# A solve level's second product as two row halves of the TensorE array, its right operand without the zero blocks

## The edit

R is stored as 256 columns, the upper 64 rows for the even chunks and the lower 64 for the odd ones, so ScalarE copies P in one instruction. The second product becomes eight matmuls with 64 rows of X (all 128 columns) and 64 columns of R; even chunks write to columns 256 to 511 of bank 6, odd chunks to those of bank 7. VectorE's subtraction reads the two banks and is split in two instructions in every level but the last.

```diff
-        R = sb("R", [P, T // 2])
+        R = sb("R", [P, T // 4])
...
+        change = psum[:, 6:8, HALF // 2:HALF]
...
+        def change_out(n, level):
+
+            q, bank = n // 2, change[:, n % 2, :]
+            if level == LEVELS - 1:
+                return bank[:, first(q)]
+            return bank.rearrange("p (d q c i) -> p q c d i", d=2, q=TB // 2, i=1 << level)[:, q]
+
+        def later_blocks(level, src, dst):
+
+            s = 1 << level
+            old = src[:, T // 2:T]
+            if level == LEVELS - 1:
+                return [(dst.rearrange("p (q g r i) -> p q g r i", g=2, r=2, i=s)[:, :, :, 1, :],
+                         old.rearrange("p (q g i) -> p q g i", g=2, i=s),
+                         change.rearrange("p g (q i) -> p q g i", i=s))]
+            c = P // (4 * s)
+            there = dst.rearrange("p (d q g c r i) -> p d q g c r i", d=2, g=2, r=2, i=s, c=c)
+            old = old.rearrange("p (q g c d i) -> p q g c d i", g=2, d=2, i=s, c=c)
+            new = change.rearrange("p g (d q c i) -> p q g c d i", d=2, i=s, c=c)
+            return [(there[:, d, :, :, :, 1, :], old[:, :, :, :, d, :], new[:, :, :, :, d, :]) for d in (0, 1)]
...
-                for q in range(TB // 2):
-                    mm = pe.matmul(dbank[1][:, chunk(q)], X[:, chunk(q)], R[:, chunk(q)], start=True, stop=True)
+                for n in range(TB):
+                    rows_, q = placed(n)
+                    mm = pe.matmul(change_out(n, level), X[rows_, chunk(q)], R[rows_, first(q)], start=True, stop=True)
...
-                for g in (0, 1):
-                    rows_ = placed(g)[0]
-                    last = out(R[rows_, :].rearrange("p (q g i) -> p q g i", g=2, i=P // 2)[:, :, g, :],
-                               dbank[0][rows_, 0:T // 4].rearrange("p (q i) -> p q i", i=P // 2))
-                last.then_inc(delta_act, 1)
+                out(R[:, :], dbank[0][:, 0:T // 4]).then_inc(delta_act, 1)
...
-                change, there = to_next(dbank[1], level, 1, Ys[level % 2])
-                old, _ = to_next(Ys[(level - 1) % 2][:, T // 2:T], level, 1, Ys[level % 2])
-                v.tensor_tensor(there, old, change, ALU.subtract).then_inc(delta_vec, 1)
+                for there, old, new in later_blocks(level, Ys[(level - 1) % 2], Ys[level % 2]):
+                    last = v.tensor_tensor(there, old, new, ALU.subtract)
+                last.then_inc(delta_vec, 1)
...
-                    v.memset(R[:, :], 0.0).then_inc(pads, 1)
```

## What the kernel has to compute

```python
L = jnp.where(strict, jnp.einsum('bhncd,bhnsd->bhncs', k_beta, k) * decay, 0.0)
rhs = jnp.concatenate([v_beta, k_beta * jnp.exp(g)[..., None]], axis=-1)
sol = lax.linalg.triangular_solve(L, rhs, left_side=True, lower=True, unit_diagonal=True)
...
qb = q.reshape(B, H, nb, SB_BLOCK, d).transpose(2, 0, 1, 3, 4)   # stick-breaking attention
...
x = x + mixed @ w_out[l]
u = causal_dwconv(n2 @ ffn_w_up[l], ffn_conv_w[l])
```

## Where the time went without the edit

| what | value |
|---|---|
| time, median of 3 runs | 968.67 us (966.85 to 969.87) |
| the profiled execution, slowest core's span | 965.9 us (cores 943.6 to 965.9) |
| TensorE matmuls busy | 920.1 us, 95% of the span |
| TensorE weight loads busy | 777.2 us, 80% |
| VectorE / ScalarE / GpSimd busy | 58% / 41% / 34% |
| ScalarE, R from PSUM, line 549 | 96 of 64x256, 378 ns each, 36.3 us |
| VectorE, subtraction, line 683 | 48 of 128x512, 686 ns each, 32.9 us |

### Profiler output for the unedited kernel

One profiled execution on the slowest core, in us unless ns is written; L12 is line 12 of the kernel. 1 busy time (PEld: TensorE's weight loads), 2 busy tenths in 40 slices (PEclk: granted clock), 3 DMA queues, 4 the chain that ended last, 5 costly groups with the idle time before them and its releaser, 6 DMA issues. The chain is left out here.

```text
span 965.9 us, 15613 instructions; the slowest of 8 cores (943.6 to 965.9 us)
## 1 busy us (share of the span) xinstructions
PE 920.1 (95%) x6176; PEld 777.2 (80%) x6176; DVE 561.8 (58%) x1071; ACT 400.4 (41%) x927; POOL 329.6 (34%) x249
## 2 busy tenths in 40 slices
PE   5999998998999899989989998999889999999997
PEld 4778877886887788778868877887779899999996
DVE  7673583468258635844682576358433423688886
ACT  7237432743545174417434542744155320322222
POOL 4742441434144214414341433045111100254443
PEclk9799998999999899989999999999989999988888
DMA  8330012103000200121120003000116838787782
GB/s 255 99 105 28 23 46 64 44 23 87 23 22 23 88 23 23 31 79 30 38 88 14 32 22 88 22 23 20 47 20 193 253 111 282 254 287 265 264 279 87
DMA packets 21848, 91.91 MB, mean 95 GB/s; under 512 B 3088, under 2 KB 4368, under 8 KB 16016
## 3 DMA queue, kind: packets, MB, share of 16 engines
q1 hardware_dynamic: 21776, 90.92, 29.4%
HBM read 90.38 MB, written 0.52 MB: 94 GB/s over the span
## 5 line engine op out<-in xcount | busy, mean ns | idle before, releaser
L300 PE MATMUL psum<-n_hi,w_hi 128*128 128x512 f32 x512 | 233.0, 455 | 11.6 <-DVE n_lo L1124 11.6
L300 PE MATMUL psum<-n_hi,w_lo 128*128 128x512 f32 x512 | 207.1, 405 | 0.0
L300 PE MATMUL psum<-n_lo,w_hi 128*128 128x512 f32 x512 | 207.1, 404 | 0.0
L300 PEld LDWEIGHTS psum<-n_hi,w_hi 128*128 128x128 f32 x512 | 100.1, 195 | 25.0 <-issue 9.6
L300 PEld LDWEIGHTS psum<-n_hi,w_lo 128*128 128x128 f32 x512 | 99.4, 194 | 23.9
L247 POOL TENSOR_TENSOR w_lo<-w_raw,w_hi 128x1024 fp32r<-128x1024 f32 x31 | 77.8, 2510 | 108.7 <-ACT w_hi L241 108.7
L300 PEld LDWEIGHTS psum<-n_lo,w_hi 128*128 128x128 f32 x512 | 100.4, 196 | 9.7
L1341 PEld LDWEIGHTS psum<-scratch,ring 128*128 128x128 f32 x704 | 95.2, 217 | 2.1 <-issue 0.5
L1341 PE MATMUL psum<-scratch,ring 128*128 128x130 f32 x704 | 95.5, 302 | 0.4 <-DVE scratch L1485 0.4
L549 ACT ACTIVATE R<-psum 64x256 f32<-64x256 f32 x96 | 36.3, 378 | 134.0 <-PE psum L510 133.4
L267 PE MATMUL psum<-n_own,wo 128*128 128x130 f32 (+1 forms) x640 | 82.9, 279 | 2.2 <-DVE pre_q L339 1.2
(11 more groups left out here) (236 smaller groups left out, 1658.1 us busy)
## 6 DMA issues: line engine op xcount, KB each, us to landing
ring<-w_tail SPq DMA_DIRECT2D x45, 1024.0 KB, 6.6
wo<-w_own SPq DMA_DIRECT2D x40, 512.0 KB, 6.9
w_raw<-w_frame SPq DMA_DIRECT2D x32, 512.0 KB, 3.7
scratch<-x_t SPq DMA_DIRECT2D x16, 256.0 KB, 8.4
x_own<-x_t SPq DMA_DIRECT2D x1, 520.0 KB, 13.6
nfw<-norm_f SPq DMA_DIRECT2D x1, 512.0 KB, 4.7
out<-scratch SPq DMA_DIRECT2D x2, 256.0 KB, 2.1
taps<-ffn_conv SPq DMA_DIRECT2D x1, 66.0 KB, 4.8
```

Of the source, the lines that this page charges most:

```text
L300: mm = pe.matmul(gemm_bank[half], w[U % 2][:, k, :], a[:, k, halves(half)], start=(k == 0 and j == 0), stop=(k == KB - 1 and j == 2))
```

## Forecast, written ahead of the run

The prediction took TensorE to bound the solve levels: the second product would cost 1.08 us per level instead of 0.81, adding 13 us over 48 levels, with nothing counted for ScalarE or VectorE. Forecast 981 us, range 962 to 992.

## Timing with the edit

New time over old: 1.0215, so slower.

The changed kernel takes 990.51 us (median of 4 runs, 989.0 to 991.22) against 968.44 us: a ratio of 1.0215 (95% interval 1.0196 to 1.0235), 22 us slower.

A forecast was written before the change was run, and what follows sets the result against it.

The forecast's parts named there:

- That a pass is bound by its load, not by the columns it moves: Second product: a 128-column load takes about 104 ns, as long as a whole pass, so halving moving columns shortens nothing.
- That the two halves load side by side: Second product: sixteen passes take 0.83 us if row halves load in parallel; otherwise 1.66 us and 53 us more overall.
- The price of switching: Around each level's second product: 0.10 us of late start and some 0.15 us of draining, taken from the column-split first product.
- That ScalarE's saved copy and VectorE's split subtraction count nothing: Solve levels: one R copy fewer saves ScalarE about 0.38 us per level, VectorE's subtraction splits; neither is waited for, so nothing counted.
- its TensorE term: Second product in 48 solve levels: 1.08 us per level instead of 0.81, adding 13 us.
- The rival: Second product: row-half loads as cheap as column-split ones, 0.71 us per level, saving 5 us: 964 us; chance of faster 0.30.

## Review

### Why the kernel became slower, and where the forecast stood

The main cause is that the split product gains nothing, because its passes wait for their weight loads, and pays for entering and leaving the row halves. The change halves the columns that a pass moves and doubles the number of passes, but each pass still loads 128 columns of X. Such loads follow each other 0.112 us apart, on the whole array or in a row half. So eight pairs of passes take as long as the eight passes before them did (0.84 us against 0.78 us from the first start to the last), and the block starts 0.10 us late and ends with 0.20 us, where it was 0.03 us, before the next projection. That is 14 of the 22 us; most of the rest is TensorE's granted clock. The experiments ran on other chips than the first measurement. With the row halves undone and everything else of the change in place, the kernel took 950.8 us against 950.3 for the kernel before; with the split product, 972.1 against 949.8 on a like chip.

**That a pass is bound by its load, not by the columns it moves: right.** The forecast drew this from the difference between a 64-column and a 128-column load in the profile before. The runs show it three ways: eight whole-array passes take 0.81 us with 128, 64 or 2 moving columns; sixteen half-row passes take 1.04 us with 128 weight columns and 0.61 us with 64. The size was near: 104 ns estimated, 112 ns measured. The Trainium skill, "TensorE: Matmul & The Clock Gate", section "LDWEIGHTS (loading the stationary operand)", gives a load as its columns divided by 1.2, in ns, whatever the rows; worked out from that, as an estimate, 107 ns for 128 columns and 53 ns for 64. These traces agree nearly on the columns (loads start 112 ns apart with 128 columns, 58 ns with 64) and on the rows (recorded lengths of 187 ns for a load of 64 rows, 191 ns for 128).

**That the two halves load side by side: right.** The trace shows a load in each half 6 to 7 ns apart. When the four products of one half were issued before those of the other, the block grew from 1.04 to 1.54 us and the time from 972 us, on a like chip, to 996 us in one run.

**The price of switching: right.** The forecast took 0.10 us of late start and 0.15 us of draining from the column-split product of the kernel before. At 43 of the 48 blocks the changed product starts 0.09 to 0.10 us late, and its 1.04 us are eight load intervals of 0.112 us and 0.14 us more. The Trainium skill, "TensorEngine Tiling (Array Packing)", Key Properties, says that a change of the tiling mode drains the engine; the late start agrees, and it is gone when the whole array is used (0.23 us again).

**That ScalarE's saved copy and VectorE's split subtraction count nothing: right.** ScalarE's copy took 18 us less in all and VectorE's subtraction 3 us more; with both and no row halves the ratio was 1.0006 (0.999 to 1.0021).

**The sum: its TensorE term was right, and a term was missing.** Forecast: 48 levels x 0.27 us = 13 us. Measured over the 48 blocks: 14 us. But the kernel lost 22 us, and 990.5 us lies only just inside the range of 962 to 992 us: the range took up what the sum didn't hold. The rest is mostly the granted clock, which the forecast left out as if TensorE's time per level were all. Once in each of seven heads TensorE waits 2.5 us for VectorE's state update, and after it the clock may fall from 2.4 to 1.2 GHz for some microseconds. In the kernel before it kept its level after one or two of the seven, and some falls lasted 3.4 us and not 6.8 us; in the changed kernel it falls after every one, mostly for 6.8 us, and the clock lost between the first and the last second product goes from 18.8 to 25.6 us, worth an estimated 5 to 7 us of time. It isn't special to the row halves: the kernel before with 16 us of ordinary matmuls and transposes added, and no row halves, took 21.8 us longer, with the same 667.1 us between those products and the same 23.9 us of lost clock as the changed kernel on a like chip.

**The rival, that the row-half loads prove as cheap as the column-split ones (964 us): wrong, and shown so.** Cutting the load to 64 columns, which leaves out half of the product, is what it took to bring a block to 0.61 us. The stretch of the solve levels was then 5.7 us shorter than with the row halves undone, near the 5 us that the rival promised, but the whole kernel took 948.9 us against 950.3 for the kernel before, a ratio of 0.9984 (0.9962 to 1.0005).

What stays open: why the fall after the wait is skipped or shorter in some heads of the kernel before. The traces show that it is, and that in two different kernels with 14 and 16 us more TensorE work no core skips one; but length alone doesn't decide it, for with the products of one half issued before the other's, where the heads are longer still, seven cores fell after every wait and one after none. Some 1 to 3 us of the 22 are assigned to nothing. And on the chips of the experiments the kernel before was not profiled, so there the split of the 22 us rests on the traces of the first chip and on the run with the row halves undone.

### What to carry to other kernels

Splitting a product by rows to skip zero blocks pays only if the passes are bound by the columns they move; compare the pass's interval with that of a product that moves very few columns under the same load. If the two are equal, as here (0.112 us), more passes with full-width loads cost, even in pairs, because the mode change comes on top. And price added TensorE time a little above its length, where the engine has a regular wait after which the clock can fall: here 16 us of added work cost 22 us.

### What the runs showed of the hardware that was not expected

- The order of issue sets how much two row halves overlap: alternating, 1.04 us; grouped by half, 1.54 us. Even grouped, the second half's passes began while three of the first half's eight were still to run.
- In the one run with the products of one half first, seven cores had a granted clock of 0.970 to 0.974 and spans of 987.9 to 994.3 us, the eighth 0.992 and 973.1 us, with the same program: the eighth shows no fall after the seven per-head waits, and ended about 17 us earlier than the middle of the others.
- The added price of the row halves lies at the block's two ends: 0.10 us before its first pass, and 0.20 us, where 0.03 us had been, after its last.
